# Gates as one stacked split product by features, and decay sums by a scan in reverse token order

## The diff under test

The tokens of blocks 1 to 7 come in reverse order. The turned gate ranks of all blocks stand in one tensor as high part, high part again and low part, stacked over partitions with two rows for the bias, and five products in split form give the gates, by features except for block 0. The decay of blocks 1 to 7 is summed along the tokens by a VectorE scan, and the sums are turned back by TensorE; block 0 keeps its products. ScalarE takes the root mean squares in two batches. The attention gate's projection stands among the state products of blocks 2 and 3. Names of engines in the diff mark which program a part belongs to.

```diff
+    put("lo_rows", np.where((r // 32 == 1) | (r == 97), -1, 0)[:, None])
...
-        cos, sin = turns((core - i) % T * P + r)
+        cos, sin = turns((core - i) % T * P + (r if i == 0 else r[::-1]))
...
+        w_gates, glT = cut(RG_parts, ZW, GK), cut(RG_parts, 1968, T * P)
+        la_hi, la_lo = (cut(RG_parts, 7680 + GK * n, GK) for n in range(2))
+        run = cut(RG, 5296, 2, (T - 1) * P + 1)
+        GATES = ((0, 0, P), (1, P, 3 * P), (2, P, 3 * P), (1, 4 * P, 4 * P), (2, 4 * P, 4 * P))
+        def gate_out(n):
+            return banks[:, (3, 6, 1, 7, 6)[n], 0:GATES[n][2] if n else GK]
+        def suffix_out(i):
+            return banks[:, 6 + i % 2, 0:GK] if i else banks[:, 3, GK:2 * GK]
...
 SyncE
-            load(w_uv, a["w_uv"], "late_w_in")
-            load(w_ukT, a["w_ukT"], "late_w_in")
+            load(w_uv, a["w_uv"], "late_in")
+            load(w_ukT, a["w_ukT"], "late_in")
+            load(x_tok[:, 0, :], a["x_tok"][:, 0, :], "x_own_in")
+            sp.wait_ge(S("decays_run"), 4)
             load(keymask, a["keymask"], "keymask_in")
-            load(x_tok[:, 0, :], a["x_tok"][:, 0, :], "x_own_in")
...
 TensorE
-                turn(banks[0:R3, b, P:2 * P], kr3[:, i % 4].rearrange("p j e -> p (j e)"))
-                turn(banks[0:GR, b, 2 * P:3 * P], zA[:, i, Z_GL:ZW]).then_inc(S("T1_done"), 1)
-            def gate(i):
-                pe.wait_ge(S("T1_copied"), 3 * i + 1)
...
-                mm(banks[:, 6, 0:GK], glT[i % 2], w_gu[:]).then_inc(S("gate_done"), 1)
+                turn(banks[0:R3, b, P:2 * P], kr3[:, i % 4].rearrange("p j e -> p (j e)")).then_inc(S("T1_done"), 1)
+            def gate_ranks(half):
+                for i in range(4 * half, 4 * half + 4):
+                    last = turn(banks[0:GR, 6 + half, P * (i % 4):P * (i % 4) + P], zA[:, i, Z_GL:Z_KR])
+                last.then_inc(S("gl_turned"), 1)
+            def gate(n):
+                which, first, tokens = GATES[n]
+                if which == 0:
+                    mm(gate_out(n), glT[:, 0:P], w_gates).then_inc(S("gate_done"), 1)
+                else:
+                    mm(gate_out(n), w_gates[:, P * (which - 1):P * which], glT[:, first:first + tokens]).then_inc(S("gate_done"), 1)
             def suffix(i):
-                pe.wait_ge(S("la_split"), i + 1)
...
-                out = banks[:, 7, 0:GK]
-                if i >= 2:
-                    for part in (la_hi, la_lo):
-                        mm(out, sums_r[:, LEVELS * P:], part[la_slot(i - 1)], start=False, stop=False, running=True)
-                mm(out, after_r, la_hi[la_slot(i)], start=(i < 2), stop=False, running=True)
-                last = mm(out, after_r, la_lo[la_slot(i)], start=False, running=True)
+                if i == 0:
+                    pe.wait_ge(S("la_split"), 1)
+                    pe.wait_ge(S("sums_ready"), 1)
+                    mm(suffix_out(0), after_r, la_hi, stop=False)
+                    last = mm(suffix_out(0), after_r, la_lo, start=False)
+                else:
+                    pe.wait_ge(S("decays_run"), 2 if i <= 3 else 4)
+                    pe.wait_ge(S("zn_ready"), 4 + (i + 1) % 2)
+                    pe.wait_ge(S("E_ready"), max(1, i - 1))
+                    for hp in range(2):
+                        last = turn(suffix_out(i)[:, P * hp:P * hp + P], run[:, hp, P * (i - 1):P * i])
                 last.then_inc(S("suf_done"), 1)
...
+            gate_ranks(0)
...
+            queries(range(0, 1))
...
+            gate_ranks(1)
+            queries(range(1, 2))
+            for n in range(3):
+                gate(n)
+            T1(0)
+            T1(1)
+            queries(range(2, 5))
+            for n in range(3, 5):
+                gate(n)
+            queries(range(5, 6))
+            suffix(0)
+            queries(range(6, KT)).then_inc(S("own_done"), 1)
+            T1(2)
+            T1(3)
+            own(1, 1, range(0, 2))
...
             rows_of(2, st, w_c[1], 512).then_inc(S("pass_done"), 1)
+            T1(4)
+            suffix(1)
+            own(1, 1, range(2, 4))
+            suffix(2)
+            T1(5)
+            suffix(3)
+            own(1, 1, range(4, 6))
+            suffix(4)
+            T1(6)
+            suffix(5)
+            own(1, 1, range(6, KT)).then_inc(S("own_done"), 1)
+            suffix(6)
+            T1(7)
...
-            own(2, 1, range(4))
...
-            own(2, 1, range(4, KT)).then_inc(S("own_done"), 1)
 
             pe.wait_ge(by_dve, at("state_ready", 2))
             mm(sm(4), ones[:], s_sq).then_inc(by_pe, 1)
...
-                       (2, 1): [lambda: cumulated(1), sample_queries_rotary],
-                       (3, 0): [sample_turned], (3, 1): [lambda: pass_c(2, 1)],
+                       (2, 0): [lambda: own_gate(range(0, 2))],
+                       (2, 1): [lambda: cumulated(1), sample_queries_rotary, lambda: own_gate(range(2, 4))],
+                       (3, 0): [sample_turned, lambda: own_gate(range(4, 6))],
+                       (3, 1): [lambda: own_gate(range(6, KT)), lambda: pass_c(2, 1)],
...
 GpSimd
-            def log_decay(i):
+            def log_decay():
...
-                g.tensor_tensor(la0[:] if i == 0 else la_r[i % 2], zmin[i % 2], zneg[i % 2], ALU.subtract).then_inc(S("la_ready"), 1)
+                g.tensor_tensor(la0[:], zmin[0], zneg[0], ALU.subtract).then_inc(S("la_ready"), 1)
...
 ScalarE
+            def gate_ranks_hi(half):
+                act.wait_ge(S("gl_turned"), half + 1)
+                c = slice(4 * P * half, 4 * P * half + 4 * P)
+                f(glT[0:GR, c], banks[0:GR, 6 + half, :], ACT.Copy).then_inc(S("gl_hi"), 1)
+                act.wait_ge(S("gl_hi"), 2 * half + 1)
+                f(glT[32:32 + GR, c], glT[0:GR, c], ACT.Copy).then_inc(S("gl_hi"), 1)
...
+            suffix_decay(7)
             act.wait_ge(S("kT_done"), 1)
-            act.wait_ge(S("la_ready"), T)
             f(kT.rearrange("p a n -> p (a n)"), banks[:, 5, 0:2 * P], ACT.Copy).then_inc(S("kT_ready"), 1)
-            suffix_decay(7)
             for i in range(1, 5):
                 keys_hi(i)
                 block_hi(i)
...
 VectorE
+            def gate_ranks_lo(half):
+                dve.wait_ge(S("gl_hi"), 2 * half + 1)
+                c = slice(4 * P * half, 4 * P * half + 4 * P)
+                v.tensor_tensor(glT[64:64 + GR, c], banks[0:GR, 6 + half, :], glT[0:GR, c], ALU.subtract).then_inc(S("gl_lo"), 1)
+            def decays_run(n):
+                which, first, tokens = GATES[n]
+                dve.wait_ge(S("ln_ready"), n + 1)
+                if n >= 3:
+                    dve.wait_ge(S("decays_run"), n - 2)
+                a = first - P
+                v.tensor_tensor_scan(run[:, which - 1, a + 1:a + 1 + tokens], zmin[which][:, 0:tokens], zneg[which][:, 0:tokens],
+                                     run[:, which - 1, a:a + 1], ALU.add, ALU.subtract).then_inc(S("decays_run"), 1)
...
             for i in range(1, 5):
                 keys_lo(i)
                 block_lo(i)
...
 host
+        own["x_tok"] = np.stack([x[(core - i) % T] if i == 0 else x[(core - i) % T][::-1] for i in range(T)], 1)
```

More of the change, by code:

```diff
@@ L39 @@
 LN_EXP_SET = 6
-Z_CKV, Z_KR, Z_GL, ZW = GK, GK + KVR, GK + KVR + ROPE, GK + KVR + ROPE + GR
+Z_CKV, Z_GL, Z_KR, ZW = GK, GK + KVR, GK + KVR + GR, GK + KVR + GR + ROPE
 ROWS = 16
@@ L197, in hybrid_step @@
         g_kv = sb("g_kv", [P, KVR])
-        w_gu = sb("w_gu", [NOPE, GK])
+        w_gu = sb("w_gu", [P, GK])
         kr3 = sb("kr3", [P, 4, 3, ROPE])
@@ L250, in hybrid_step @@
         shW = cut(RG, 0, ZW)
[L251 to L257, removed]
-        E_r = [cut(RG, 1456 + GK * j, GK) for j in range(2)]
-        zneg, zmin = ([cut(RG, at + GK * j, GK) for j in range(2)] for at in (1968, 2480))
-        glT = [cut(RG, 2992 + P * j, P, rows=slice(0, NOPE)) for j in range(2)]
+        w_gates, glT = cut(RG_parts, ZW, GK), cut(RG_parts, 1968, T * P)
+        E_r = [cut(RG, 1456 + GK * j, GK) for j in range(2)]
+        after_r, sums_r = cut(RG_parts, 2992, P), cut(RG_parts, 3248, (LEVELS + 1) * P)
+        la_hi, la_lo = (cut(RG_parts, 7680 + GK * n, GK) for n in range(2))
+        run = cut(RG, 5296, 2, (T - 1) * P + 1)
+        zmin = [kd0[:], cut(RG, 688, 512), cut(RG, 7090, 512)]
+        zneg = [kdsum[:], cut(RA, 1536, 512), cut(RA, 2048, 512)]
+        GATES = ((0, 0, P), (1, P, 3 * P), (2, P, 3 * P), (1, 4 * P, 4 * P), (2, 4 * P, 4 * P))
[3 more added lines that the diff above has]
+            return banks[:, 6 + i % 2, 0:GK] if i else banks[:, 3, GK:2 * GK]
         sums = cut(RG, 3248, (LEVELS + 1) * P)
@@ L429, in _ @@
             load(w_gu[:], a["w_gu"], "w_gu_in")
-            load(pt[:], a["pt"], "pt_in")
+            load(pt[:], a["pt"], "w_gu_in")
             for j in range(4):
@@ L545, in T1 @@
                 if i >= 2:
-                    pe.wait_ge(S("T1_copied"), 3 * (i - 1))
+                    pe.wait_ge(S("T1_copied"), 2 * (i - 1))
                 else:
```

(218 more changed lines are left out.)

95 lines of the change are left out of this document (31 added, 64 removed).

## What the kernel has to compute

```
h = x * (1 + scale) + shift;  z = h @ w_in
cq, ckv, kr, g_mla, gq, gk, gv, glr, g_gla = split(z)
log_a = log_sigmoid(glr @ w_gate_up + b_gate) / 16          # gate rank 16 -> 256 key features
# prompt, gated linear attention, causal, 4 heads (keys 64, values 128):
b = cumsum(log_a);  state <- exp(b_last) * state + (k * exp(b_last - b))^T @ v
o = (q * exp(b)) @ state + decayed causal products inside the block
# prompt, latent attention, 8 heads: softmax(q_nope k_nope^T + q_rope k_rope^T) @ v
y = LayerNorm(alpha * x + gate * (concat(mla * silu(g_mla), rms_norm(o) * silu(g_gla)) @ w_out))
```

## The kernel as it stood

| what | value |
|---|---|
| time, median of 3 runs | 247.82 us (247.49 to 247.90) |
| the profiled execution | 247.87 us |
| its span, slowest core | 246.1 us (the 8 cores 243.8 to 246.1) |
| TensorE busy, weight loads | 222.1 us (90%), 164.2 us |
| VectorE, ScalarE, GpSimd busy | 118.0, 100.6, 51.1 us |
| granted TensorE clock, mean | 0.989 to 0.996 |
| moved by DMA | 44.78 MB |
| chain that ended last | TensorE 86%, VectorE 5%, DMA 3%, ScalarE 2% |

### Profiler output for the unedited kernel

How to read it: one execution, slowest core, us unless ns; L and a number is a source line. 1 busy time by engine, 2 the same in 40 slices (tenths; PEclk the granted TensorE clock), 3 DMA queues, 4 the chain that set the end, 5 groups by cost and what they waited for, 6 DMA issues and landing times.

```text
span 246.1 us, 4824 instructions; the slowest of 8 cores (243.8 to 246.1 us)
## 1 busy us (share of the span) xinstructions
PE 222.1 (90%) x1897; PEld 164.2 (67%) x1897; DVE 118.0 (48%) x279; ACT 100.6 (41%) x246; POOL 51.1 (21%) x105
## 2 busy tenths in 40 slices
PE   0479999999989999999999889999999899999980
PEld 0167897975767654569878756777866887856650
DVE  0051353413475776391494238652953556621175
ACT  4133344414458844734620044475971543300010
POOL 2000000002787656806542300020000000000000
PEclk9999999999999999999999999999999999999996
DMA  5999999974999999200055896290034992000002
GB/s 107 293 322 340 308 339 339 325 200 163 277 300 291 338 348 361 82 1 3 0 146 197 227 311 234 72 301 13 0 88 165 301 277 116 3 0 0 3 0 87
DMA packets 9382, 44.78 MB, mean 182 GB/s; under 512 B 1744, under 2 KB 2704, under 8 KB 7184
## 3 DMA queue, kind: packets, MB, share of 16 engines
q1 hardware_dynamic: 8912, 41.86, 53.2%
q0 software_dynamic: 448, 2.62, 3.6%
HBM read 43.60 MB, written 0.87 MB: 181 GB/s over the span
## 4 chain that ended last, share of the span: by engine, by line
PE 86%; DVE 5%; DMA 3%; ACT 2%; issue 2%; SPq 0%; DVEq 0%; ACTq 0%
PE banks L496 71%; PE banks L955 8%; PE banks L499 6%; DMA s_RA<-w_scale 3%; ACT s_RH_parts L1266 1%; DVE s_RA L1982 1%; DVE s_small L1984 1%; DVE s_attT L1795 1%; DVE s_RA L1980 1%; DVE s_RA L1996 1%; DVE s_RH_parts L1859 1%; DVE s_ZA L1612 0%; ACT s_junk L1266 0%; SPq L406 0%; DVE s_RA L2001 0%
## 5 line engine op out<-in xcount | busy, mean ns | idle before, releaser
L496 PE MATMUL banks<-s_RA_parts,s_RH_parts 128*128 128x432 f32 x192 | 43.4, 381 | 2.7 <-DVE s_RH_parts L1585 2.7
L496 PEld LDWEIGHTS banks<-s_RA_parts,s_RH_parts 128*128 128x128 f32 x192 | 37.3, 200 | 7.3 <-DVE s_RH_parts L1585 2.8
L1585 DVE TENSOR_TENSOR s_RH_parts<-s_RX,s_RH_parts 128x256 fp32r<-128x256 f32 x32 | 11.6, 419 | 21.7 <-ACT s_RH_parts L1266 21.7
L955 PE MATMUL banks<-s_RB_parts,s_RA_parts 128*128 128x256 f32 x112 | 21.6, 292 | 0.0
L955 PEld LDWEIGHTS banks<-s_RB_parts,s_RA_parts 128*128 128x128 f32 x112 | 17.3, 190 | 1.4 <-DVE s_RX_parts L1722 0.8
L955 PE MATMUL banks<-s_RB_parts,s_RX_parts 128*128 128x256 f32 x56 | 15.8, 281 | 0.0
L1266 ACT ACTIVATE s_ZA<-banks 128x256 f32<-128x256 f32 (+2 forms) x8 | 3.7, 467 | 28.1 <-PE banks L496 28.0
L496 PE MATMUL banks<-s_RB,s_qt_mix 128*128 128x256 f32 (+1 forms) x48 | 14.9, 458 | 0.0
L496 PE MATMUL banks<-s_RH,s_hO 128*128 128x512 f32 x32 | 14.6, 599 | 0.0
L1266 ACT ACTIVATE s_RH_parts<-banks 128x1024 fp32r<-128x1024 f32 x8 | 8.2, 1024 | 14.1 <-PE banks L496 9.8
L1266 ACT ACTIVATE s_RG<-banks 128x512 f32<-128x512 f32 (+3 forms) x20 | 8.7, 448 | 12.7 <-PE banks L499 6.6
(11 more groups left out here) (280 smaller groups left out, 433.8 us busy)
## 6 DMA issues: line engine op xcount, KB each, us to landing
s_RB<-w_shift SPq DMA_DIRECT2D x4, 1024.0 KB, 24.4
s_RB<-w_c SPq DMA_DIRECT2D x2, 2048.0 KB, 13.9
s_RX<-x_tok SPq DMA_DIRECT2D x8, 512.0 KB, 20.2
s_RH<-w_c SPq DMA_DIRECT2D x2, 2048.0 KB, 18.2
s_RB<-w_gatec SPq DMA_DIRECT2D x2, 2048.0 KB, 11.0
s_RB<-w_out SPq DMA_DIRECT2D x2, 2048.0 KB, 13.9
s_RA<-w_scale SPq DMA_DIRECT2D x3, 1024.0 KB, 17.1
s_RX<-x_T SPq DMA_DIRECT2D x3, 768.0 KB, 20.3
```

What stands on the lines that cost most here:

```text
L496: return nc.tensor.matmul(out, lhsT, rhs, start=start, stop=stop, skip_group_check=running)
L955: last = nc.tensor.matmul(out, v, w, start=(first and n == 0), stop=(i == T - 1 and k % 2 == 1 and n == 2), skip_group_check=True)
L1585: v.tensor_tensor(hT_lo[:, u % 8], x_part(i, part), hT_hi[:, u % 8], ALU.subtract).then_inc(S("U_lo"), 1)
```

## Timing with the edit

Run time stayed within half a per cent, up by 0.5%.

The changed kernel takes 249.35 us against 247.74 us, each a median of 10 runs. The ratio is 1.005, 95% interval 1.0038 to 1.0062; like all ratios here it leaves out runs in which one die had a lower clock throughout (four of the changed kernel's ten, the other six of which have a median of 249.05 us), and in the last two experiments, where that befell every run of both kernels, the cores of the other die are compared. It is slower by half a per cent. The profiled execution took 248.86 us, span 247.1 us; before 247.87 and 246.1, so 1.0 us more.

The account below looks back on a forecast made before the run. TensorE was taken to bound the kernel up to the state products, with a sample-state chain ending alongside. State products 5.6 us earlier, 7.2 us more behind, some 0.6 us off: 248.8 us, range 245.6 to 251.0.

Parts of the forecast that it names:

- TensorE loses about 6 us of gate and sum work: Gates and decay sums on TensorE: products of 5.6 and 5.9 us give way to fewer, about 6 us less.
- Another chain, decay of block 7, splits, sample state, sets the start, and the diff leaves this order as it is: Ahead of the state products: ScalarE and VectorE work up to the sample state holds TensorE's small product; start at 104.8 us.
- The decay of block 1 leaves ScalarE at about 87.5, that of block 7 at 95.5: Decays after the scan: first at 87.5 us, then GpSimd at 0.74 + 0.73 us a block, block 7 at 95.5.
- The prediction's way to a faster kernel: Batched gates finish early, GpSimd's chain starts at 84, state products at 101, giving 245.5 us; chance of faster 0.35.
- From decay to state 8.9 us and 0.4 us for kT: Between block 7's decay and the state products: 8.9 us as before, plus 0.4 us for the copy of kT.
- The state stage carries 7.2 us more and has hardly a wait to fill: State products on TensorE: the moved third own projection adds 7.2 us, with hardly a wait there for it to fill.
- Behind the state stage nothing changes much: After the state products: not much change in time, so the stage's later end carries through to 248.8 us.
- 0.6 us had been allowed for: Start of the chain to the state products: some 0.6 us taken off the forecast time for a tighter start.

Follow-up runs that it names:

- the last two experiments: Changed kernel with the small sample-state product moved among block 2's products: 245.06 us against 253.41 before; changed kernel with GpSimd's mask copy put back: span 245.9 against 246.4 us.

## Review

### Why the prediction was right, and where its steps were not

The main cause of the outcome: the change takes work from TensorE, but the state products can't start before VectorE has split four blocks into high and low parts and updated the sample state, because one small product in TensorE's order waits for that state. TensorE had nothing to do from 95.3 us and waited 8.0 us. So the state products started only 6.8 us earlier, while the attention gate's projection of 7.2 us, which stood in front of them before, stands behind their start now, and the idle time left 2.2 us of slow clock behind it; 1.6 us came back later, in the gated output. That makes the 1.0 us by which the profiled execution is longer. With that one small product moved among the products of block 2 and all the rest of the change in place, the median span of a core was 238.6 us against 246.4 for the kernel before on the same chip, 7.8 us less.

- *TensorE loses about 6 us of gate and sum work.* Right: 11.5 us became 4.7, 6.8 less. Together with the projection this was to bring TensorE to the state products near 97; it was free at 95.3.
- *Another chain, decay of block 7, splits, sample state, sets the start, and the diff leaves this order as it is.* Right, and it carried the forecast. The start was forecast at 104.8 us, and was 103.7.
- *The decay of block 1 leaves ScalarE at about 87.5, that of block 7 at 95.5.* The term was mis-sized: 84.9 and 92.7. GpSimd's pace of about 1.5 us a block was right. TensorE turned block 1's sums as early as 84.0, for the queries and the pass ahead of them ran with hardly a wait. The prediction's way to a faster kernel was a start at 84, with the state products at 101 and 245.5 us (its own sum gives 245.3). The start of 84.9 is almost that, and yet this way didn't come about: from decay to state took 1.2 us longer than in its sum, and the slow clock took 2.2 us more.
- *From decay to state 8.9 us and 0.4 us for kT.* Mis-sized: it took 10.5 us (92.7 to 103.2). Two of VectorE's splits took 1.75 and 1.25 us where they take 1.22 and 0.41 alone, with GpSimd at work beside them. One reason is that the change moves GpSimd's copy of the mask behind its decayed keys (lines that the diff above leaves out), and so beside the splits. With this copy alone put back to its old place, the wait for the state was 7.1 instead of 8.0 us.
- *The state stage carries 7.2 us more and has hardly a wait to fill.* Right: 7.17 us. The kernel before with nothing but this projection moved took 1.038 of its time, 9.4 us more, the projection and the slow clock behind a wait of 6.7 us.
- *The clock.* The prediction had no term for it, and this was its largest omission. 8.0 us without work took the granted clock from 1.00 to 0.50, and block 1's products took 5.13 us instead of 2.96. With the wait filled by 7 us of products that nobody reads, the clock stayed at 1.00, block 1's took 2.96 us, and the kernel took 0.9948 of the time before instead of 1.005: 2.5 us less.
- *Behind the state stage nothing changes much.* Wrong: the change also puts the four full products of the gated output ahead of the four of half height (lines that the diff above leaves out), and that saves 1.6 us in the trace. With only this order undone the changed kernel took 251.4 us, 1.7 us more by the ratios.

So the forecast of 248.8 us, for a measured 249.0 by the ratio, owes its closeness to errors that almost cancel, which is luck: 2.2 us of slow clock not foreseen stand against 1.6 us of gain overlooked and a start 1.1 us earlier than forecast, of which 0.6 us had been allowed for. The direction rests on the chain, which the runs bear out.

With the projection alone back in its old place the changed kernel took 0.991 of the time before, so the gates and the scan by themselves are no loss. It isn't a full cure: the early TensorE then waits 4.9 us for that projection's weights, which land at 97.6 us, and at 98.2 in the kernel before. The change had outrun two things at once, VectorE's chain and the DMA queue.

### What to carry to other kernels

Before work is taken from the busiest engine, look for what ends at the same moment on another engine: here TensorE's last slice and VectorE's sample state were done within 0.3 us of each other, so of the 15 us by which TensorE came earlier to the product that needs this state, 8.0 became waiting. Price such a wait with the clock too, since work at half the clock follows it, and look for a single wait of a side task in the in-order stream; with one product moved, the same rewrite made the cores 7.8 us faster than before instead of leaving the kernel half a per cent slower. Read a diff to its end: a loop that is merely reordered can be worth more (1.6 us here) than the whole change in time.

### What the runs showed of the hardware

- TensorE was granted 1.00 until 98 us, in the middle of its wait of 8.0 us, then 0.50, still 0.50 with the state products running up to 108 us, and 1.00 again from 110. A fall to 0.50 was also seen behind waits of 6.7 and of 4.9 us, and none where the wait was filled with work down to 1.1 us. The Trainium skill, TensorE: Matmul & The Clock Gate, Part 1, describes a gate with just these two levels that follows how busy the array has been; the trace agrees. The wait of 7.0 us with which the changed kernel begins reads 1.00 all the same, but eight matmul instructions right behind it took 1.08 us, as long as sixteen of the same at 20 us, so this first reading is in doubt; no run settles it.
- In full float32, eight products that alternate between 128 and 64 rows of the array cost 0.41 us each; four of one height and then four of the other cost 1.86 us together, 0.23 each. The Trainium skill, TensorEngine Tiling (Array Packing), Key Properties, says: "Changing tiling mode (not just tile) drains the TensorE". The two orders agree with that, and eight products that keep to 128 rows, 129 columns each, took 0.24 us each.
- VectorE's subtraction of two operands in SBUF took 1.75 us instead of 1.22 beside a GpSimd instruction, and one of 0.41 took 1.25. The Trainium skill, SBUF — State Buffer, Who interferes with whom, has such an instruction of VectorE contend with one of GpSimd that reads SBUF; the trace agrees, and also shows the reverse, GpSimd's multiplication at 1.75 us instead of 0.73 beside a split that had begun just before it.
- A VectorE scan of 384 float32 columns took 1.01 us, and two of 512 took 2.57 together. TensorE never waited for one.
